# Unread matrix products in three waits of the tensor engine, in a two-block transformer kernel

**Profile.** The page is one execution under the profiler, slowest core; times in us unless marked ns, Lnnn a source line. Parts: engine busy times, 40 slices in busy tenths (PEclk is TensorE's granted clock), DMA queues, the critical chain, the costliest instruction groups (busy, mean ns, idle before and its releaser), DMA issues.

```text
span 2237.9 us, 28630 instructions
## 1 busy us (share of the span) xinstructions
PE 2167.8 (97%) x12022; PEld 1779.8 (80%) x12022; DVE 1361.6 (61%) x1795; ACT 559.2 (25%) x1105; POOL 48.7 (2%) x31
## 2 busy tenths in 40 slices
PE   8999998899999999999999999999999999999998
PEld 5788885568788668887888888888888888888887
DVE  5124547985571474885787754554888437977633
ACT  4110006861221462374311110221100003111101
POOL 0000000000010020300000000000000000000000
PEclk9899997999799999999999999999999999999999
DMA  7233322312131012202222222222222232222322
GB/s 308 98 127 119 126 65 59 82 61 95 36 126 63 33 57 75 77 18 95 76 94 98 105 82 91 97 95 103 84 83 74 99 101 87 100 88 99 110 94 76
DMA packets 34241, 204.54 MB, mean 91 GB/s; under 512 B 4801, under 2 KB 5057, under 8 KB 14657
## 3 DMA queue, kind: packets, MB, share of 16 engines
q1 hardware_dynamic: 32736, 197.99, 25.4%
q10 hardware_dynamic: 1376, 4.72, 0.6%
HBM read 191.16 MB, written 2.10 MB: 86 GB/s over the span
## 4 chain that ended last, share of the span: by engine, by line
PE 86%; DVE 8%; ACT 3%; issue 2%; DMA 1%; DVEq 0%; SPq 0%; ACTq 0%
PE ps L437 23%; PE ps L438 22%; PE ps L439 22%; PE ps L536 3%; PE ps L538 3%; PE ps L537 3%; PE ps L691 2%; DVE stat L2236 2%; PE ps L585 1%; PE ps L1332 1%; PE ps L568 1%; PE ps L791 1%; PE ps L1024 1%; DVE h2lo L2062 1%; ACT prob L1568 1%
## 5 line engine op out<-in xcount | busy, mean ns | idle before, releaser
L1940 DVE CAST whi<-raw 128x2048 fp32r<-128x2048 f32 (+2 forms) x148 | 172.2, 1164 | 440.2 <-DMA raw<-in_ffn_out 107.7
L437 PE MATMUL ps<-h2hi,whi 128*128 128x512 f32 (+1 forms) x1084 | 416.9, 385 | 3.4 <-DVE h2lo L2062 3.0
L439 PE MATMUL ps<-h2hi,wlo 128*128 128x512 f32 (+1 forms) x1084 | 412.6, 381 | 0.0
L438 PE MATMUL ps<-h2lo,whi 128*128 128x512 f32 (+1 forms) x1084 | 412.5, 381 | 0.0
L1943 DVE TENSOR_TENSOR wlo<-raw,whi 128x2048 fp32r<-128x2048 f32 (+2 forms) x148 | 320.2, 2164 | 5.1
L437 PE MATMUL ps<-h1hi,whi 128*128 128x512 f32 (+1 forms) x768 | 271.7, 354 | 3.4 <-DVE h1lo L2144 1.4
L438 PE MATMUL ps<-h1lo,whi 128*128 128x512 f32 (+1 forms) x768 | 269.5, 351 | 0.0
L439 PE MATMUL ps<-h1hi,wlo 128*128 128x512 f32 (+1 forms) x768 | 267.5, 348 | 0.0
L437 PEld LDWEIGHTS ps<-h2hi,whi 128*128 128x128 f32 x1084 | 203.7, 188 | 44.6 <-DVE h2lo L2062 3.0
L439 PEld LDWEIGHTS ps<-h2hi,wlo 128*128 128x128 f32 x1084 | 203.7, 188 | 39.3
L438 PEld LDWEIGHTS ps<-h2lo,whi 128*128 128x128 f32 x1084 | 203.8, 188 | 37.7
(11 more groups left out here) (330 smaller groups left out, 3333.3 us busy)
## 6 DMA issues: line engine op xcount, KB each, us to landing
raw<-in_ffn_in SPq DMA_DIRECT2D x44, 1024.0 KB, 4.9
raw<-in_even SPq DMA_DIRECT2D x16, 1024.0 KB, 7.8
mod_w<-in_mod SPq DMA_DIRECT2D x6, 2048.0 KB, 19.1
raw<-in_odd SPq DMA_DIRECT2D x12, 1024.0 KB, 4.9
raw<-in_sgu_v SPq DMA_DIRECT2D x12, 1024.0 KB, 4.8
raw<-in_sgu_u SPq DMA_DIRECT2D x12, 1024.0 KB, 4.9
raw<-in_sgu_out SPq DMA_DIRECT2D x16, 768.0 KB, 4.2
raw<-in_ffn_out SPq DMA_DIRECT2D x16, 704.0 KB, 4.0
```

What stands on the lines that cost most here:

```text
L437: pe.matmul(o, r(lhi), r(rhi), start=first, stop=False, **kw)
L438: pe.matmul(o, r(lhi), r(rlo), start=False, stop=False, **kw)
L439: return pe.matmul(o, r(llo), r(rhi), start=False, stop=last, **kw)
L1940: step(dve.tensor_copy(whi[:, slot, 0:width].bitcast(F32R), raw[:, slot, 0:width]))
```

**Timings so far.**

| what | value |
|---|---|
| time, median of 3 runs | 2233.91 us (2232.59 to 2235.75) |
| span of the profiled execution | 2237.9 us |
| PE (TensorE matmul) busy | 2167.8 us, 97% of the span |
| PEld (TensorE weight load) busy | 1779.8 us, 80% |
| DVE (VectorE) busy | 1361.6 us, 61% |
| ACT (ScalarE) busy | 559.2 us, 25% |
| chain that ended last, by engine | PE 86%, DVE 8%, ACT 3%, issue 2%, DMA 1% |
| granted TensorE clock, 336 to 392 us | slice 7 of 40: 0.7 of full speed |

**Reference program.**

```python
for l in range(DEPTH):                      # DEPTH = 2: an even and an odd layer
    hx = rms_norm(x, norm_pre[l]) * (1.0 + sc_x) + sh_x
    hc = rms_norm(ctx, norm_pre[l]) * (1.0 + sc_c) + sh_c
    px = hx @ w_in                          # even: 1024 x 4096, odd: 1024 x 3072
    pc = hc @ (w_in if need_ctx else w_in[:, BRANCH_W:3 * BRANCH_W])
    mx, mc = even_mixer(...) if l % 2 == 0 else odd_mixer(...)
    x = x + g_x * rms_norm(mx @ w_out[l], norm_post[l])
...
def diff_attend(q, k, v, lam):              # the core of even_mixer
    s = jnp.einsum('bqhmd,bkhmd->bhmqk', q, k).astype(jnp.float32) * (A_QK ** -0.5)
    p = jax.nn.softmax(s, axis=-1)
    a = p[:, :, 0] - lam * p[:, :, 1]
    return jnp.einsum('bhqk,bkhd->bqhd', a, v.astype(jnp.float32))
```

**Change tried.**

`warm_array` gets a parameter for the bank it writes. Two products are put ahead of the wait for the last gate of the even projections, three behind the first two units' scores, one behind the sums of each of the first seven feature tiles, and two behind the spreading of the norm's inverse root. Each writes a bank that nobody reads before it is written anew. One product is two instructions of 512 columns.

```diff
@@ sums_by_tile
                     last = column_sums(sq[kt % 2], tiles, kt == 0, kt == KT - 1)
                     if kt < KT - 1:
                         last.then_inc(n_tile, 1)
+                        warm_array(1, 0)
                 last.then_inc(n_mm, 1)
...
-            def warm_array(times):
+            def warm_array(times, bank=7):
 
                 for _ in range(times):
-                    pe.matmul(ps[:, 7, :], ident, mats.rearrange("p m n -> p (m n)"), start=True, stop=True)
+                    pe.matmul(ps[:, bank, :], ident, mats.rearrange("p m n -> p (m n)"), start=True, stop=True)
...
+            warm_array(2)
             pe.wait_ge(b_read, 4)
             even_scores(0)
             even_scores(1)
+            warm_array(3)
             pe.wait_ge(mod_ready, 8)
...
             ctx_sums(0)
             sums_by_tile("pre1", range(4))
             spread("pre1", range(4))
+            warm_array(2, 0)
             pe.wait_ge(c_rt, 1)
             mod_panel(1, 11)
```

**Effect.** The edit cost 0.6% of the run time.

| what | before | after |
|---|---|---|
| time, median of 10 runs each, on the same chip | 2235.66 us (2232.59 to 2243.79) | 2248.20 us (2245.31 to 2258.13) |
| ratio after to before, 95% interval | | 1.006 [1.0045, 1.0074] |
| span of the profiled execution | 2237.9 us | 2245.7 us |
| PE busy | 2167.8 us | 2176.5 us |
| DVE busy | 1361.6 us | 1362.0 us |

The kernel became slower by 0.6%: 0.006 x 2235.66 = 13.4 us, with an interval of 10 to 17 us. Columns of the timeline of TensorE in the kernel after: start us, length us, engine, line, operation [idle before <-releaser].

A forecast was written before the change was run, and what follows sets the result against it. VectorE was taken to set the pace at the first scores, TensorE to be the path in the column sums. The terms +11.9 +2.7 -1.5 -0.5 = +12.6 us led to a predicted 2246 us, range 2231 to 2249.

The forecast's parts named there:

- the clock would have fallen before the first of these products: Column sums ahead of the odd projections: nothing added before the first tile's sums, so the seven products run at half clock.
- +11.9 us for the seven products: Among the column sums, TensorE itself the path: seven products at half clock, 7 x 1.7 us.
- +2.7 us for the two products behind the spreading: Ahead of the odd pair: two products add 3.4 us, partly hidden by the 0.75 us pause, leaving 2.7 us.
- -1.5 us for the pair at full clock: Odd pair: the two products stand dense against the modulation product, so the clock may rise sooner, 1.5 us back.
- -0.5 us for the first scores: First scores: VectorE sets the pace, products fit TensorE's gaps, full clock only shortens VectorE's few pauses, 0.5 us off.
- What follows is dense TensorE work, so it carries to the end: Behind the odd pair: the summed +12.6 us reaches the kernel's end, with no further term.
- The strongest rival: Products lift the clock early; sums and products take 13.3 us, spreading and pair save 2.5 us: about 2230 us; no own chance.

**Why the prediction was right in direction and cause, and wrong in its base and range.**

**The main cause.** The kernel became 13.4 us slower (ratio 1.006, interval 1.0045 to 1.0074), and most of it comes from seven unread products that run at half clock among the column sums ahead of the odd projections, which are themselves the path. With a product behind it, each feature tile took 3.42 us in place of 1.71 us, and the sums 25.06 us in place of 13.81 us. The seven products alone, put into the kernel before, cost 0.43% (0.28% to 0.58%); the changed kernel without them stood at 0.9992 of before (0.9977 to 1.0007); and with products of 128 columns in place of 512 each cost 0.42 us in place of 1.71 us, and the kernel was again level with before (1.0008). So it is their length, not the products at the first scores, those behind the spreading of the inverse root, or a delay to the squares that ScalarE hands over. In us the seven alone (+9.6, 6 to 13) and the rest alone (-1.8, -5 to +2) add up to 7.8, less than 13.4 (10 to 17), which their intervals allow.

**Why the clock did not help.** The prediction said that the clock would have fallen before the first of these products and would not rise while the sums run. It was 0.50 from 565 to 590 us. With three more products in the two waits ahead of the sums, and nothing else changed, it was 1.00 throughout the sums, a tile with its product took 1.75 us, and the stretch from the sums of the context tokens, just ahead, to the odd pair, the first products of the odd projections, 19.94 us in place of 34.48 us. The clock at the first tile's sums thus decides the price of the products. The Trainium skill, "TensorE: Matmul & The Clock Gate", Part 1, says that the throttled state is the default and that activity releases it; the two levels 0.50 and 1.00 of this case are the two states that it lists. The same page of the Trainium skill, under "HAM oscillation", advises for thin matrices to restructure the loop so that the engine stays warm. No run here restructured a loop; keeping the engine warm by unread products was worth little by itself: in one profiled execution, the kernel with the waits ahead filled and no product among the sums needed 19.28 us for the same stretch, 0.66 us less, though its clock fell to 0.50 on the way.

**The terms of the sum.** The prediction had +11.9 us for the seven products, and the trace shows 25.06 - 13.81 = 11.25 us. It had +2.7 us for the two products behind the spreading; from there to the odd pair it became 594.94 - 588.83 = 6.11 us from 3.73 us, or +2.4 us. It had -1.5 us for the pair at full clock; the pair's first ten products need 597.13 - 594.94 = 2.19 us up to the tenth's start, and needed 593.03 - 589.05 = 3.98 us, or -1.8 us. It had -0.5 us for the first scores; from their start to the first tile's sums the changed kernel took 225.38 us in place of 226.90 us, or -1.5 us. The same stretch took 224.5 to 226.7 us in the four other kernels with products at the scores, and 227.0 us in the one without, so this gain is somewhere between 0.2 and 2.4 us; that VectorE is busy 3.93 of 4.00 us there at either clock fits with its being small. Together the trace gives 11.25 + 2.4 - 1.8 - 1.5 = 10.3 us, against +12.6 us forecast and 13.4 us (10 to 17) timed. That the forecast sum comes closer to the timed change than the trace's own terms do is partly luck. The pair's tenth product before:

```profile
593.03 0.42 PE L437 MATMUL ps<-h1hi,whi 128*128 128x512 f32 x1
```

**The step that failed.** Two terms were put at nothing. The first is the uncertainty of the base: the forecast added its +12.6 us to 2233.91 us, the median of three runs, as if that were the time of before. Ten runs of the kernel before gave 2235.66 us, 1.75 us more, and 25 runs in the experiments 2240.55 us; single runs went from 2232.59 to 2245.01 us. The second is the step "What follows is dense TensorE work, so it carries to the end", which left no term for the work behind. Behind the odd pair's tenth product the changed kernel's profiled execution needs 2245.7 - 597.13 = 1648.57 us to the end, the one of before 2237.9 - 593.03 = 1644.87 us: 3.7 us more, in work that the change does not touch. With only 3 us between 2246 us and its upper end of 2249 us the range had room for neither: the changed kernel's median was 2248.2 us, 1.006 times the 2235.66 us of before is 2249.1 us, and its single runs went up to 2258.13 us.

Where the 3.7 us arise can be read in the traces. At two places VectorE waits longer for a panel of weights that comes by DMA, 5.41 us in place of 4.41 us near 1435 us, and 7.39 us in place of 4.88 us here, first in the kernel before, then in the changed one:

```profile
1856.20 1.23 DVE L1940 CAST whi<-raw 128x2048 fp32r<-128x2048 f32 x1 [4.88 <-DMA raw<-in_ffn_in]
```

```profile
1864.32 1.23 DVE L1944 CAST whi<-raw 128x2048 fp32r<-128x2048 f32 x1 [7.39 <-DMA raw<-in_ffn_in]
```

The same TensorE products start 1.2 and 2.1 us later by these two waits. The other 0.4 us is what is left of shorter differences both ways, among them half-clock stretches: the execution of before has one at 805 to 808 us, the changed one two, near 907 and 1077 us. Over the seven profiled executions of this case the stretch from the pair's tenth product to the end took 1644.6 to 1648.6 us, the longest in the changed kernel. Why its panels came later no run shows, nor whether they did so in the timed runs as well.

**The strongest rival.** It said that a clock lifted early by the products would give 13.3 us for sums and products and about 2230 us, some 4 us under before. The price was right: with three more products ahead, the sums took 13.30 us and the kernel stood at 0.9981 of before, 4.3 us less (2 to 7). The condition failed: in the kernel as changed the clock stood at 0.50 from the second tile to the last, with the products in between.

**What to carry to other kernels.**

Before you put unread products into a wait, look at the granted clock at the place and at who waits there: at half clock a product costs twice as much (a feature tile's sums with one product took 3.42 us at 0.50 and 1.75 us at 1.00), and where TensorE is itself the path, as in a row of one-column products, there is no wait to hide it in. Work that is to keep the clock up belongs into the pauses ahead of the slow stretch, and even then compare with the stretch left alone: here the clock held by products saved less than the products took (19.94 us with them, 19.28 us without). And before you forecast a change of some 0.5%, time the kernel before more than three times: here its single runs lay up to 12 us apart.

**What the runs showed of the hardware that was not expected.**

One unread product behind each feature tile's sums left the clock at 0.50 through 25.06 us of sums when the clock had fallen before. When three more products had kept it up to the first tile, the same products held it at 1.00 through 13.30 us of sums. With these three but without the seven, the clock fell to 0.50 in the midst of one-column products that kept the weight loads busy 4.13 of 5.00 us.

The time ahead of any changed work varies, for the most part with the clock. A window of the kernel before, and then of the kernel after, in the even projections:

```profile
80.00:92.00 12.00, 10.49 (x69) 6.63 (x64) 0.67 (x4) 1.15 (x3) 0.00 (x0) 0.54 0.01 1
```

```profile
80.00:92.00 12.00, 10.49 (x86) 8.14 (x82) 0.67 (x4) 1.15 (x3) 0.00 (x0) 1.00 0.01 1
```

The same program up to here ran this part at 0.54 in one execution and at 1.00 in the other. The same products start at 81.44 and 80.72 us near its beginning and at 93.92 and 88.06 us behind its end, so the lead grows there from 0.7 to 5.9 us, of the 6.2 us at the first scores.
